# Down-projection weight sums by adding DMAs, the norm factor multiplied on VectorE, and a new order of VectorE's and SyncE's queues in a two-layer encoder

## The chip, the cores and the metric

The kernel runs on one core of a Trainium2 chip. The metric is the device time of one execution in microseconds (us). The kernel before was run three times, and its median is compared with the median of the changed kernel. One further execution was profiled; the rows below are from it.

## The reference, cut to what matters

Two layers work on x of 512 tokens by 1024 features. Each layer has a token mixer and a gated feed-forward part with a short convolution. All of it is float32.

```python
def conv_ffn(h, w_up, conv_w, conv_b, w_down):
    u = h @ w_up
    gate, up = u[..., :D_FF], u[..., D_FF:]          # D_FF = 2816
    gp = jnp.pad(gate, ((0, 0), (CONV_W - 1, 0), (0, 0)))
    conv = conv_b + sum(conv_w[i] * gp[:, i:i + S] for i in range(3))
    return (jax.nn.silu(conv) * up) @ w_down

for i in range(2):
    h = rmsnorm(x, mix_norm[i])
    x = x + (swa_sink_attention(h, ...) if i == 0 else gla(h, ...))   # each ends with "@ w_o"
    x = x + conv_ffn(rmsnorm(x, ffn_norm[i]), ...)
return rmsnorm(x, final_norm)
```

## The kernel before, in words

**Three matmuls for one.** A float32 product is made of three fast ones: each operand is split into a high part (ScalarE rounds it, XH, WH, DH, AH) and a low part (VectorE subtracts: XL, WL, DL, AL), and TensorE adds high·high, high·low and low·high. So each weight tile costs one ScalarE copy and one VectorE subtraction ("the low") before TensorE may use it.

**Up phase.** The feed-forward part of a layer goes over its 22 tiles of D_FF in two chunks, of 6 and of 5 pairs of tiles. A tile takes two units of 24 matmuls (128x512, line L444): the gate into PSUM bank 0 or 2, the values into bank 1 or 3. VectorE multiplies the gate with the norm factor R (`evacuate_gate`, L1294), ScalarE and VectorE make the convolution, ScalarE the SiLU, GpSimd multiplies the SiLU with R (`gate`, L1834), and VectorE multiplies the result with the values in PSUM (`gated`, L1311). Two tiles make one pair of activation blocks: VectorE forms sums (`even_sums`, `odd_sums`), ScalarE the high parts AH, VectorE the low parts AL.

**Down phase.** After each chunk the down projection is done by a 2x2 block scheme with seven products instead of eight (Z1, W11, W12, Z2, Z4, Z3, W22). Four rounds, n to n+3, make two output tiles each; the four down phases of the kernel are 28 products each. A product is 18 matmuls (128x256, L497) in a 6-pair chunk and 15 in a 5-pair chunk. Its weights are either loaded (W11, W12, W22) or sums of loaded ones: Z1 = W21 + W22, Z3 = W21 + W11, Z2 = Z1 + W11, Z4 = Z2 + W12. In round n, Z1 and Z3 are loaded as W21 into `DRAW["Z1"]` and `Z3RAW`, and GpSimd adds W22 and W11 by an accumulating DMA (`add_quarter`, L1839). In the later rounds W21 and W22 are loaded into RAW21 and RAW22 and VectorE adds them: `sum_z1` (L1356), `sum_z3` (L1363); `sum_z2` is L1374, `sum_z4` L1385.

**Order.** Every engine has its instructions in one queue that is written out by hand, and waits on semaphores at its head. VectorE's queue in a down phase (`down_rounds`) is a row of lows (`weight_lo`, L1348), sums, and takes (`take_...`, L1393), which add a finished product from PSUM to X. TensorE waits for both: a product needs its low (`down_lo`), and the next product into the same bank needs the take of the last one (`x_taken`): Z2 that of W11, Z4 that of Z1, Z3 that of Z2, W22 that of Z3.

In the second chunk of the first layer the next layer's input is prepared as tiles of X are completed: `x_tile` on ScalarE (XH and the square), `x_lo` on VectorE (L1277), and the sum of squares on GpSimd (`sum_square`, L1824). At the end of a mixer, an output projection's units go into X (`x_add`, L1284), then `x_lo`, then the low of a weight unit further on (`lo_unit`, L1260). Z4, Z3 and W22 share memory with weight slots 2 and 3. RW (gated activations) and GS (the gate) are free during a down phase.

Of the kernel before, what the change touches and what calls it, by code (L numbers as in the profile page):

```python
# [31 lines left out]
P = 128  # L32
# [58 lines left out]
def trunk(nc, xT, gains, w_qkv, sinks, rel_bias, w_o, w_bin, w_ga, w_gate, b_norm, w_bo, w_up, conv_w, conv_b,  # L91
          w_down0, w_down1, onehot, ident, causal, causal_pair, out, bias_rows):
    with ExitStack() as ctx:
# [81 lines left out]
        RAW21 = place("RAW21", [P, PAIRS[0] * P], at=place_at[0] - 32 * TH)  # L175
        RAW22 = place("RAW22", [P, PAIRS[0] * P], at=place_at[0] - 20 * TH)
        GS = place("GS", [P, 2, T + 2])
        end_ffn = place_at[0]
# [73 lines left out]
        silu_ready, slr_ready, ah_ready, al_ready = sem("silu_ready"), sem("slr_ready"), sem("ah_ready"), sem("al_ready")  # L252
# [12 lines left out]
        plain = {name: sem(f"plain_{name}") for name in ("Z1", "Z3", "W11", "W12", "W22")}  # L265
        raw21_landed, raw22_landed = sem("raw21_landed"), sem("raw22_landed")
        added = {name: sem(f"added_{name}") for name in ("Z1", "Z3")}
        summed = {name: sem(f"summed_{name}") for name in ("Z1", "Z2", "Z3", "Z4")}
# [33 lines left out]
        def _(sp):  # L302
# [24 lines left out]
            def load_21(n):  # L327

                sp.dma_start(RAW21[:, 0:down_cols(n)], quarter(n, "W21")).then_inc(raw21_landed, 16)

            def load_22(n):

                sp.dma_start(RAW22[:, 0:down_cols(n)], quarter(n, "W22")).then_inc(raw22_landed, 16)

            def load_up(layer, chunk):

                u0, n = UP[layer], 4 * (2 * layer + chunk)
                first, last = 2 * F0[chunk], 2 * (F0[chunk] + 2 * PAIRS[chunk])
                load_all(u0, w_up[layer], first + (SLOTS if chunk else 0), last - SLOTS)
                sp.dma_start(DRAW["Z1"][:, 0:down_cols(n)], quarter(n, "W21")).then_inc(plain["Z1"], 16)  # L340
                sp.dma_start(Z3RAW[:, 0:down_cols(n)], quarter(n, "W21")).then_inc(plain["Z3"], 16)
                load_down(n, "W11")
                load_down(n, "W12")
                for j in range(last - SLOTS, last):
                    load(u0 + j, w_up[layer, j])
                sp.wait_ge(unit_done, u0 + last)
                load_down(n, "W22")
                sp.wait_ge(t_ready, FT * layer + F0[chunk] + 2 * PAIRS[chunk])
                load_21(n + 1)
                sp.wait_ge(al_ready, AL_LAYER * layer + AL_COUNT[chunk] + 2 * PAIRS[chunk] + 1)  # L350
# [80 lines left out]
        def _(pe):  # L431
# [426 lines left out]
        def _(act):  # L858
# [64 lines left out]
            def weight_hi(n, name):  # L923

                if name in ("Z1", "Z3") and n % 4 == 0:
                    act.wait_ge(added[name], 16 * (n // 4 + 1))
                elif name in ("Z1", "Z3"):
                    act.wait_ge(summed[name], later(n))
# [4 lines left out]
                if name == "Z3":  # L933
                    act.wait_ge(*((unit_done, chunk_end(n)) if n % 4 == 0 else (down_done, COUNT[n - 1, "Z3"])))
                c = slice(0, down_cols(n))
                raw = DRAW[name] if name != "Z3" else RAW22 if n % 4 else Z3RAW
                nc.scalar.copy(DH[name][:, c], raw[:, c]).then_inc(down_hi[name], 1)  # L937

            def up_steps(layer, chunk):
# [22 lines left out]
                odd_step(pairs - 2)  # L962
                hi_unit(u0 + 4 * pairs - 1)
# [284 lines left out]
        def _(dve):  # L1248
# [101 lines left out]
            def sum_z1(n):  # L1350

                dve.wait_ge(raw21_landed, 16 * later(n))
                dve.wait_ge(raw22_landed, 16 * later(n))
                dve.wait_ge(down_done, COUNT[n - 1, "Z1"])
                c = slice(0, down_cols(n))
                tt(DRAW["Z1"][:, c], RAW21[:, c], RAW22[:, c], ALU.add).then_inc(summed["Z1"], 1)  # L1356

            def sum_z3(n):

                dve.wait_ge(summed["Z1"], later(n))  # L1360
                dve.wait_ge(plain["W11"], 16 * (n + 1))
                c = slice(0, down_cols(n))
                tt(RAW22[:, c], RAW21[:, c], DRAW["W11"][:, c], ALU.add).then_inc(summed["Z3"], 1)  # L1363

            def sum_z2(n):

                if n % 4:
                    dve.wait_ge(summed["Z1"], later(n))
                    dve.wait_ge(down_done, COUNT[n - 1, "Z2"])
                else:  # L1370
                    dve.wait_ge(added["Z1"], 16 * (n // 4 + 1))
                dve.wait_ge(plain["W11"], 16 * (n + 1))
                c = slice(0, down_cols(n))
                tt(DRAW["Z2"][:, c], DRAW["Z1"][:, c], DRAW["W11"][:, c], ALU.add).then_inc(summed["Z2"], 1)  # L1374
# [43 lines left out]
            def up_steps(layer, chunk):  # L1418
# [3 lines left out]
                def odd_step(i):  # L1422
# [4 lines left out]
                    even_lo(layer, chunk, i)  # L1427
                    lo(4 * i + (u0 + 6), 2)

                evacuate_gate(layer, f0, 0)  # L1430
                lo_unit(u0 + 3)
                convolve(layer, f0, 0)
                lo_unit(u0 + 4)
                with dve.Fori(0, pairs - 2, 1) as i:
# [14 lines left out]
                sum_z2(n)  # L1449
# [560 lines left out]
```

## Time and profile before

| what | value |
|---|---|
| median of 3 runs | 1113.72 us (1111.28 to 1113.85) |
| the profiled execution's own time | 1112.34 us |
| its span in the profile | 1110.5 us |
| TensorE (PE) busy, share of the span | 1078.2 us, 97% |
| VectorE (DVE) | 765.6 us, 69% |
| ScalarE (ACT) | 490.3 us, 44% |
| GpSimd (POOL) | 158.5 us, 14% |
| granted TensorE clock, mean | 0.995 |

The profile shows one execution. Busy shares are means over stages that have different limits. TensorE's matmuls overlap, so a busy TensorE is read better from how many matmuls start in a stretch than from its busy time.

### The profile page before, as it was taken

To read this page: it belongs to the slowest core of one execution; us is meant where nothing else is said; L and a number is where in the kernel's file an instruction comes from. 1 tells how busy PE (TensorE), PEld (TensorE's weight loads), DVE (VectorE), ACT (ScalarE), POOL (GpSimd) and SP (SyncE) were. 2 spreads that over 40 slices of the span, in tenths; PEclk is the share of its full clock that TensorE was granted. 3 is DMA by queue.
4 is the path that set the end of the run, shared out by engine and by line. 5 is a ranking of instruction groups with operands and counts; after the bars stand their busy time and mean duration, and the time that the engine had idled before them with its cause. 6 is when DMAs were issued, how large, how long until landed. Compare 5 with 4: busy or idle time off the path is not lost.

```text
span 1110.5 us, 15662 instructions
## 1 busy us (share of the span) xinstructions
PE 1078.2 (97%) x5896; PEld 919.9 (83%) x5896; DVE 765.6 (69%) x1061; ACT 490.3 (44%) x755; POOL 158.5 (14%) x126
## 2 busy tenths in 40 slices
PE   6999999999999999989999999999999999999986
PEld 5888778888999888879788888878888999888886
DVE  4588666676986565998343656866676986565986
ACT  6366554443433334445652245444443433434442
POOL 6100030112000112012020221030112000112012
PEclk9999999999999999999999999999999999999998
DMA  6512032225242224241222211132225242224232
GB/s 193 157 59 74 22 112 95 94 94 169 88 146 100 95 95 154 73 141 64 76 77 95 81 52 58 59 112 95 94 94 171 86 155 92 95 94 155 72 117 88
DMA packets 39704, 112.38 MB, mean 101 GB/s; under 512 B 4769, under 2 KB 9537, under 8 KB 39650
## 3 DMA queue, kind: packets, MB, share of 16 engines
q1 hardware_dynamic: 34592, 106.45, 28.2%
q0 software_dynamic: 1152, 2.88, 1.6%
q10 hardware_dynamic: 3906, 2.31, 1.1%
q8 instruction: 36, 0.59, 0.2%
q14 instruction: 18, 0.15, 0.0%
HBM read 108.21 MB, written 2.88 MB: 100 GB/s over the span
## 4 chain that ended last, share of the span: by engine, by line
PE 43%; DVE 6%; ACT 2%; issue 1%; DMA 1%; POOL 0%; DVEq 0%; ACTq 0%; POOLq 0%
PE PS L444 33%; PE PS L497 6%; DVE WL L1260 1%; DVE DL_Z L1348 1%; PE PS L744 1%; ACT WH L863 1%; DVE DL_W L1348 1%; DVE X L1789 0%; PE PS L776 0%; PE PS L763 0%; DVE X L1393 0%; ACT SQ L893 0%; PE PS L747 0%; DVE DRAW_Z L1385 0%; DMA RAW<-w_down 0%
## 5 line engine op out<-in xcount | busy, mean ns | idle before, releaser
L444 PE MATMUL PS<-XH,WH 128*128 128x512 f32 x992 | 394.3, 397 | 8.7 <-DVE XL L1277 8.6
L444 PE MATMUL PS<-XH,WL 128*128 128x512 f32 x992 | 387.4, 391 | 0.0
L444 PE MATMUL PS<-XL,WH 128*128 128x512 f32 x992 | 387.1, 390 | 0.0
L444 PEld LDWEIGHTS PS<-XH,WH 128*128 128x128 f32 x992 | 186.9, 188 | 52.5 <-issue 11.4
L1260 DVE TENSOR_TENSOR WL<-WRAW,WH 128x1024 fp32r<-128x1024 f32 x137 | 193.4, 1412 | 51.5 <-ACT WH L863 50.8
L444 PEld LDWEIGHTS PS<-XL,WH 128*128 128x128 f32 x992 | 187.1, 189 | 39.2 <-issue 1.7
L444 PEld LDWEIGHTS PS<-XH,WL 128*128 128x128 f32 x992 | 186.8, 188 | 39.3
L863 ACT CAST WH<-WRAW 128x1024 fp32r<-128x1024 f32 x137 | 142.4, 1043 | 156.3 <-DMA WRAW<-w_up 99.5
L1834 POOL TENSOR_TENSOR CV<-CV,R 128x512 f32<-128x512 f32 x40 | 62.1, 1553 | 498.7 <-ACT CV L909 498.7
L497 PE MATMUL PS<-AH,DH_Z 128*128 128x256 f32 x352 | 99.5, 283 | 7.9 <-DVE X L1393 7.3
L1294 DVE TENSOR_TENSOR GS<-PS,R 128x512 f32<-128x512 f32 x44 | 30.4, 692 | 110.7 <-PE PS L444 110.5
L497 PE MATMUL PS<-AH,DL_Z 128*128 128x256 f32 x352 | 98.2, 279 | 0.0
L497 PE MATMUL PS<-AL,DH_Z 128*128 128x256 f32 x352 | 98.2, 279 | 0.0
L497 PE MATMUL PS<-AH,DH_W 128*128 128x256 f32 x264 | 73.7, 279 | 3.3 <-DVE X L1393 3.3
L497 PEld LDWEIGHTS PS<-AH,DH_Z 128*128 128x128 f32 x352 | 66.9, 190 | 10.0 <-DVE X L1393 8.5
L903 ACT ACTIVATE CV<-GS,CONVB,CONVW 128x512 f32<-128x512 f32 x44 | 36.0, 819 | 88.7 <-DVE GS L1294 88.7
L497 PE MATMUL PS<-AL,DH_W 128*128 128x256 f32 x264 | 73.2, 277 | 0.0
L497 PE MATMUL PS<-AH,DL_W 128*128 128x256 f32 x264 | 73.1, 277 | 0.0
L937 ACT CAST DH_Z<-DRAW_Z 128x768 fp32r<-128x768 f32 (+1 forms) x48 | 37.5, 782 | 76.7 <-DVE DRAW_Z L1356 49.0
L497 PEld LDWEIGHTS PS<-AL,DH_Z 128*128 128x128 f32 x352 | 66.9, 190 | 0.2
L497 PEld LDWEIGHTS PS<-AH,DL_Z 128*128 128x128 f32 x352 | 66.9, 190 | 0.0
L1824 POOL TENSOR_TENSOR SS<-SS,SQ 128x512 f32<-128x512 f32 x33 | 45.9, 1392 | 104.2 <-ACT SQ L893 101.5
(219 smaller groups left out, 1515.1 us busy)
## 6 DMA issues: line engine op xcount, KB each, us to landing
WRAW<-w_up SPq DMA_DIRECT2D x88, 512.0 KB, 3.2
WRAW<-w_bin SPq DMA_DIRECT2D x24, 512.0 KB, 3.2
DRAW_W<-w_down SPq DMA_DIRECT2D x24, 384.0 KB, 3.7
DRAW_W<-w_down SPq DMA_DIRECT2D x24, 320.0 KB, 3.4
WRAW<-w_qkv SPq DMA_DIRECT2D x11, 512.0 KB, 4.5
RAW<-w_down SPq DMA_DIRECT2D x12, 384.0 KB, 3.0
RAW<-w_down SPq DMA_DIRECT2D x12, 320.0 KB, 2.9
WRAW<-w_o SPq DMA_DIRECT2D x7, 512.0 KB, 3.2
```

What stands on the lines that cost most here:

```text
L444: last = mm(PS[:, bank], w[:, c:c + P], x[:, kb], start=start and n == 0 and w is wh and x is hi, stop=stop and n == len(kbs) - 1 and w is wl)
L497: last = mm(PS[:, bank, 0:TH], w[:, c], act_part[:, kb, x], start=start and kb == 0 and w is DH[name] and act_part is AH, stop=kb == PAIRS ...
L744: mm(PS[:, B4, c], EN[:, h, c], EP[:, h, c], start=True, stop=True)
L863: nc.scalar.copy(WH[s][:], WRAW[s][:]).then_inc(hi_ready, 1)
L903: A(CV[:, par], GS[:, par, 2:T + 2], ACT.Identity, bias=CONVB[:, layer, tile], scale=CONVW[:, layer, tile, 2]).then_inc(c0_ready, 1)
L937: nc.scalar.copy(DH[name][:, c], raw[:, c]).then_inc(down_hi[name], 1)
L1260: tt(WL[s][:], WRAW[s][:], WH[s][:].bitcast(F32), ALU.subtract).then_inc(lo_ready, 1)
L1294: tt(GS[:, par, 2:T + 2], PS[:, 2 * par], R[:], ALU.mult).then_inc(unit_evac, 2)
L1348: tt(DL[name][:, c], raw[:, c], DH[name][:, c].bitcast(F32), ALU.subtract).then_inc(down_lo[name], 1)
L1824: nc.gpsimd.tensor_tensor(SS[:], SS[:], SQ[:, par], ALU.add).then_inc(ss_ready, 1)
L1834: nc.gpsimd.tensor_tensor(CV[:, j], CV[:, j], R[:], ALU.mult).then_inc(slr_ready, 1)
```

## The change

- The sums Z1 and Z3 of the later three rounds are no longer made on VectorE. W21 is loaded twice, into two of four new tiles WSUM0 to WSUM3 (on the memory of RW and GS), and GpSimd adds W22 or W11 to them by an accumulating DMA, as it did in the first round alone.
- SyncE's loads stand in another order and wait for other things.
- GpSimd's multiplication of the SiLU with R is gone. VectorE multiplies the values in PSUM with R (`values`), and then, in place, with the SiLU (`gated`).
- At the end of an up phase and in the four rounds VectorE's lows, sums and takes stand in another order. The six `x_lo` of the first layer's second chunk all stand in the last round; before, four stood in the second and third.
- At the end of both output projections the low of a weight unit stands between `x_add` and `x_lo` instead of behind `x_lo`.

TensorE's order of products and units is the same. The core of the diff:

```diff
-        RAW21 = place("RAW21", [P, PAIRS[0] * P], at=place_at[0] - 32 * TH)
-        RAW22 = place("RAW22", [P, PAIRS[0] * P], at=place_at[0] - 20 * TH)
+        sums_at = place_at[0] - 32 * TH
         GS = place("GS", [P, 2, T + 2])
+        WSUM = [place(f"WSUM{i}", [P, PAIRS[0] * P], at=sums_at + 4 * i * PAIRS[0] * P) for i in range(4)]
...
+        def with_sum(n, name):
+            if n % 4 == 0:
+                return DRAW["Z1"] if name == "Z1" else Z3RAW
+            return WSUM[((3, 1) if name == "Z1" else (0, 2))[n % 2 == 0]]
...
+            def load_21(n, name):
+                sp.dma_start(with_sum(n, name)[:, 0:down_cols(n)], quarter(n, "W21"))\
+                    .then_inc(first_half[name, n % 2], 16)
...
+                sp.wait_ge(conv_ready, FT * layer + F0[chunk] + 2 * PAIRS[chunk])
+                load_21(n + 1, "Z1")
                 sp.wait_ge(unit_done, u0 + last)
                 load_down(n, "W22")
-                sp.wait_ge(t_ready, FT * layer + F0[chunk] + 2 * PAIRS[chunk])
-                load_21(n + 1)
-                sp.wait_ge(al_ready, AL_LAYER * layer + AL_COUNT[chunk] + 2 * PAIRS[chunk] + 1)
-                load_22(n + 1)
...
             def weight_hi(n, name):
-                if name in ("Z1", "Z3") and n % 4 == 0:
-                    act.wait_ge(added[name], 16 * (n // 4 + 1))
-                elif name in ("Z1", "Z3"):
-                    act.wait_ge(summed[name], later(n))
+                if name in ("Z1", "Z3"):
+                    act.wait_ge(added[name, n % 2], 16 * (n // 2 + 1))
...
+            def values(layer, m, par):
+                dve.wait_ge(unit_done, UP[layer] + 2 * m + 2)
+                tt(RW[:, 3 * par:3 * par + 2], halves(PS[:, 2 * par + 1]), halves(R[:]), ALU.mult)\
+                    .then_inc(value_ready, 1)
+
             def gated(layer, m, par):
...
-                dve.wait_ge(unit_done, u + 2)
-                dve.wait_ge(slr_ready, FT * layer + m + 1)
...
-                tt(RW[:, 3 * par:3 * par + 2], halves(PS[:, 2 * par + 1]), halves(CV[:, par]), ALU.mult)                    .then_inc(gated_ready, 1)
+                dve.wait_ge(value_ready, FT * layer + m + 1)
+                dve.wait_ge(silu_ready, FT * layer + m + 1)
+                rows = RW[:, 3 * par:3 * par + 2]
+                tt(rows, rows, halves(CV[:, par]), ALU.mult).then_inc(gated_ready, 1)
...
             for m in range(6):
                 x_add(A_O + m, m, m % 4)
+                if m >= 2:
+                    lo_unit(A_O + 3 + m)
                 x_lo(1, m)
-                if m >= 1:
-                    lo_unit(A_O + 4 + m)
...
-                def gate(m, j):
-                    pool.wait_ge(silu_ready, m + (FT * layer + 1))
-                    nc.gpsimd.tensor_tensor(CV[:, j], CV[:, j], R[:], ALU.mult).then_inc(slr_ready, 1)
...
+                    for m in range(n, n + 3):
+                        add_quarter(m, "Z1")
+                        add_quarter(m, "Z3")
                     if chunk:
+                        sum_square(st + 1, 0)
+                    add_quarter(n + 3, "Z1")
+                    if chunk:
+                        sum_square(st + 1, 1)
+                    add_quarter(n + 3, "Z3")
```

The built order shows three places. First VectorE at the end of the first layer's second up phase and into round 0 of its down phase (RW are the gated activations, AL their lows, DL a weight's low, X the tile that a take adds to); before:

```order
L1460 TENSOR_TENSOR CV_91<-CV_91,R_86 128x512 [waits silu_ready]
L1311 TENSOR_TENSOR RW_116<-PS,CV_91 128x512 [waits slr_ready,unit_done]
L1323 TENSOR_TENSOR RW_116<-RW_116 128x256 [waits gated_ready]
L1324 TENSOR_TENSOR RW_116<-RW_116 128x256
L1326 SCALAR_TENSOR_TENSOR RW_116<-RW_116 128x256 [waits nt2_ready]
L1339 TENSOR_TENSOR AL_115<-RW_116,AH_114 128x512 [waits ah_ready]
L1341 TENSOR_TENSOR AL_115<-RW_116,AH_114 128x768 [waits ah_ready]
L1393 TENSOR_TENSOR X_85<-X_85,PS 128x256 [waits down_done] x2
```

and now:

```order
L1315 TENSOR_TENSOR RW_116<-PS,R_86 128x512 [waits unit_done]
L1323 TENSOR_TENSOR RW_116<-RW_116,CV_91 128x512 [waits silu_ready,value_ready]
L1335 TENSOR_TENSOR RW_116<-RW_116 128x256 [waits gated_ready]
L1336 TENSOR_TENSOR RW_116<-RW_116 128x256
L1338 SCALAR_TENSOR_TENSOR RW_116<-RW_116 128x256 [waits nt2_ready]
L1351 TENSOR_TENSOR AL_115<-RW_116,AH_114 128x512 [waits ah_ready]
L1387 TENSOR_TENSOR X_85<-X_85,PS 128x256 [waits down_done]
L1351 TENSOR_TENSOR AL_115<-RW_116,AH_114 128x768 [waits ah_ready]
L1359 TENSOR_TENSOR DL_Z2_79<-DRAW_Z2_80,DH_Z2_78 128x640 [waits down_hi_Z2]
L1387 TENSOR_TENSOR X_85<-X_85,PS 128x256 [waits down_done]
```

The take of W11 now stands between the two halves of the last low, and the low of Z2, which stood ahead of this piece, stands behind them.

Second, VectorE in round 1 of the same down phase; before:

```order
L1348 TENSOR_TENSOR DL_Z2_79<-DRAW_Z2_80,DH_Z2_78 128x640 [waits down_hi_Z2]
L1393 TENSOR_TENSOR X_85<-X_85,PS 128x256 [waits down_done]
L1348 TENSOR_TENSOR DL_Z4_64<-DRAW_Z4_65,DH_Z4_63 128x640 [waits down_hi_Z4]
L1277 SCALAR_TENSOR_TENSOR XL_50<-X_85,GAIN_96,XH_49 128x512 [waits xh_ready]
L1356 TENSOR_TENSOR DRAW_Z1_74<-RAW21_117,RAW22_118 128x640 [waits down_done,raw22_landed,raw21_landed]
L1393 TENSOR_TENSOR X_85<-X_85,PS 128x256 [waits down_done]
L1277 SCALAR_TENSOR_TENSOR XL_50<-X_85,GAIN_96,XH_49 128x512 [waits xh_ready]
L1393 TENSOR_TENSOR X_85<-X_85,PS 128x256 [waits x_taken,down_done]
```

and now:

```order
L1359 TENSOR_TENSOR DL_Z4_64<-DRAW_Z4_65,DH_Z4_63 128x640 [waits down_hi_Z4]
L1387 TENSOR_TENSOR X_85<-X_85,PS 128x256 [waits down_done]
L1359 TENSOR_TENSOR DL_Z3_67<-WSUM0_118,DH_Z3_66 128x640 [waits down_hi_Z3]
L1387 TENSOR_TENSOR X_85<-X_85,PS 128x256 [waits down_done]
L1387 TENSOR_TENSOR X_85<-X_85,PS 128x256 [waits x_taken,down_done]
L1359 TENSOR_TENSOR DL_W22_70<-DRAW_W22_71,DH_W22_69 128x640 [waits down_hi_W22]
```

The two `x_lo` and the sum Z1 no longer stand ahead of the take of W11 (the first of the two takes that follow one another now, and the one behind the sum before); the low of Z3 does.

Third, SyncE's queue from the end of that up phase (DRAW are weight quarters that are used as they are); before:

```order
L325 DMA DRAW_W22_71<-w_down1 128x640 [waits unit_done]
L329 DMA RAW21_117<-w_down1 128x640 [waits t_ready]
L333 DMA RAW22_118<-w_down1 128x640 [waits al_ready]
L325 DMA DRAW_W11_77<-w_down1 128x640 [waits down_done]
L325 DMA DRAW_W12_83<-w_down1 128x640 [waits down_done]
L329 DMA RAW21_117<-w_down1 128x640 [waits summed_Z3]
L333 DMA RAW22_118<-w_down1 128x640 [waits down_lo_Z3]
```

and now:

```order
L332 DMA WSUM3_121<-w_down1 128x640 [waits conv_ready]
L328 DMA DRAW_W22_71<-w_down1 128x640 [waits unit_done]
L328 DMA DRAW_W11_77<-w_down1 128x640 [waits down_done]
L328 DMA DRAW_W12_83<-w_down1 128x640 [waits down_done]
L332 DMA WSUM0_118<-w_down1 128x640 [waits al_ready]
L332 DMA WSUM1_119<-w_down1 128x640
L332 DMA WSUM2_120<-w_down1 128x640
L332 DMA WSUM3_121<-w_down1 128x640 [waits down_lo_Z1]
```

The load for round 1's Z1 goes out ahead of the end of the up phase. The one for its Z3 and both for round 2 go out together once W12 of round 0 is done.

## Rows read from the trace of the kernel before

**Rows 1.** The page's first part: busy time of each engine, share of the span, instructions.

```profile
PE 1078.2 (97%) x5896; PEld 919.9 (83%) x5896; DVE 765.6 (69%) x1061; ACT 490.3 (44%) x755; POOL 158.5 (14%) x126
```

**Rows 2.** Windows: from:to and length, each engine's busy time, then clock, DMA share, GB/s.

```profile
core 0: us, PE busy (x) PEld busy (x) DVE busy (x) ACT busy (x) POOL busy (x), PEclk, DMA share, GB/s
292.71:351.60 58.89, 58.00 (x506) 57.61 (x504) 48.94 (x74) 22.13 (x28) 0.00 (x0) 1.00 0.41 135
460.41:517.13 56.72, 51.08 (x421) 49.99 (x420) 51.51 (x80) 26.88 (x41) 7.39 (x6) 0.97 0.38 121
875.78:934.59 58.81, 57.99 (x506) 57.71 (x505) 48.75 (x74) 22.19 (x28) 0.00 (x0) 1.00 0.41 135
1043.40:1095.01 51.61, 47.76 (x406) 46.73 (x405) 43.73 (x72) 23.09 (x36) 7.49 (x6) 1.00 0.33 103
321.00:351.60 30.60, 30.60 (x273) 30.60 (x271) 22.96 (x35) 10.61 (x13) 0.00 (x0) 1.00 0.35 117
503.52:517.13 13.61, 13.61 (x122) 13.61 (x121) 11.98 (x18) 7.09 (x11) 2.59 (x2) 1.00 0.20 64
499.00:501.00 2.00, 2.00 (x12) 2.00 (x11) 2.00 (x4) 0.63 (x1) 0.00 (x0) 0.50 0.77 309
160.07:166.59 6.52, 5.89 (x26) 4.24 (x24) 3.66 (x5) 4.12 (x6) 2.57 (x2) 1.00 0.23 80
743.03:749.65 6.62, 5.89 (x25) 4.24 (x23) 3.67 (x5) 2.94 (x5) 2.57 (x2) 1.00 0.24 79
205.67:227.43 21.76, 21.76 (x97) 18.02 (x96) 14.86 (x18) 8.79 (x11) 3.20 (x2) 1.00 0.28 96
```

**Rows 3.** Timeline of TensorE, second down phase: start, length, instruction, [idle before <-releaser].

```profile
466.36 0.38 PE L497 MATMUL PS<-AH,DH_Z 128*128 128x256 f32 x1 [0.48 <-DVE X L1393]
...
482.03 0.38 PE L497 MATMUL PS<-AH,DH_Z 128*128 128x256 f32 x1 [1.61 <-DVE X L1393]
...
496.67 0.38 PE L497 MATMUL PS<-AH,DH_Z 128*128 128x256 f32 x1 [2.47 <-DVE X L1393]
```

**Rows 4.** Timeline of VectorE, second down phase, round 1.

```profile
478.92 0.74 DVE L1277 SCALAR_TENSOR_TENSOR XL<-X,GAIN,XH 128x512 fp32r<-128x512 f32 x1
479.94 1.70 DVE L1356 TENSOR_TENSOR DRAW_Z<-RAW,RAW 128x640 f32<-128x640 f32 x1 [0.28 <-issue]
...
481.90 0.74 DVE L1277 SCALAR_TENSOR_TENSOR XL<-X,GAIN,XH 128x512 fp32r<-128x512 f32 x1
```

**Rows 5.** Timeline of VectorE, end of the second up phase and round 0.

```profile
461.17 0.69 DVE L1460 TENSOR_TENSOR CV<-CV,R 128x512 f32<-128x512 f32 x1
...
464.68 0.96 DVE L1341 TENSOR_TENSOR AL<-RW,AH 128x768 fp32r<-128x768 f32 x1 [0.30 <-ACT AH L978]
465.56 0.75 DVE L1393 TENSOR_TENSOR X<-X,PS 128x256 f32<-128x256 f32 x2
466.22 0.82 DVE L1348 TENSOR_TENSOR DL_Z<-DRAW_Z,DH_Z 128x640 fp32r<-128x640 f32 x1
466.95 0.82 DVE L1348 TENSOR_TENSOR DL_Z<-Z3RAW,DH_Z 128x640 fp32r<-128x640 f32 x1
```

**Rows 6.** Timeline of VectorE, end of the first output projection.

```profile
158.76 0.68 DVE L1284 TENSOR_TENSOR X<-PS,X 128x512 f32<-128x512 f32 x1
160.23 0.75 DVE L1277 SCALAR_TENSOR_TENSOR XL<-X,GAIN,XH 128x512 fp32r<-128x512 f32 x1 [0.79 <-ACT XH L892]
161.69 1.54 DVE L1260 TENSOR_TENSOR WL<-WRAW,WH 128x1024 fp32r<-128x1024 f32 x1 [0.71 <-ACT WH L863]
```

**Rows 7.** DMA issues, two stretches: tiles, queue, count, size, median us to landing.

```profile
DRAW_Z<-w_down POOLq DMA_DIRECT2D x1, 320.0 KB, 4.6
Z3RAW<-w_down POOLq DMA_DIRECT2D x1, 320.0 KB, 5.8
...
RAW<-w_down SPq DMA_DIRECT2D x3, 320.0 KB, 2.9
```

**Rows 8.** Timeline of GpSimd: an adding DMA's issue, and a sum of squares.

```profile
440.49 0.87 POOL L1839 DMA_DIRECT2D DRAW_Z<-w_down  x1 [0.64 <-POOL CV L1834]
...
479.69 1.27 POOL L1824 TENSOR_TENSOR SS<-SS,SQ 128x512 f32<-128x512 f32 x1 [3.50 <-ACT SQ L893]
```

More of the change, by code:

```diff
@@ L264, in trunk @@
         t_ready, nt2_ready, gated_ready = sem("t_ready"), sem("nt2_ready"), sem("gated_ready")
[L265 to L268, printed above, removed]
+        plain = {name: sem(f"plain_{name}") for name in ("W11", "W12", "W22")}
+        first_half = {(name, r): sem(f"first_half_{name}_{r}") for name in ("Z1", "Z3") for r in range(2)}
+        added = {(name, r): sem(f"added_{name}_{r}") for name in ("Z1", "Z3") for r in range(2)}
+        summed = {name: sem(f"summed_{name}") for name in ("Z2", "Z4")}
         down_hi = {name: sem(f"down_hi_{name}") for name in PRODUCTS}
@@ L366, in load_round @@
                     load_down(n + 1, "W12")
-                if r < 2:
-                    sp.wait_ge(summed["Z3"], later(n + 1))
-                    load_21(n + 2)
+                if r == 0:
+                    layer, chunk = n // 8, n // 4 % 2
+                    sp.wait_ge(al_ready, AL_LAYER * layer + AL_COUNT[chunk] + 2 * PAIRS[chunk] + 1)
+                    load_21(n + 1, "Z3")
+                    load_21(n + 2, "Z1")
+                    load_21(n + 2, "Z3")
+                if r == 1:
+                    sp.wait_ge(down_lo["Z3"], n + 1)
+                    load_21(n + 2, "Z3")
                 if src is not None and r == 2:
@@ L1346, in weight_lo, with sum_z2 @@
                 c = slice(0, down_cols(n))
-                raw = DRAW[name] if name != "Z3" else RAW22 if n % 4 else Z3RAW
+                raw = with_sum(n, name) if name in ("Z1", "Z3") else DRAW[name]
                 tt(DL[name][:, c], raw[:, c], DH[name][:, c].bitcast(F32), ALU.subtract).then_inc(down_lo[name], 1)
[L1350 to L1360, printed above, removed]
+            def sum_z2(n):
+                dve.wait_ge(added["Z1", n % 2], 16 * (n // 2 + 1))
+                if n % 4:
+                    dve.wait_ge(down_done, COUNT[n - 1, "Z2"])
                 dve.wait_ge(plain["W11"], 16 * (n + 1))
                 c = slice(0, down_cols(n))
[L1363 to L1374, printed above, removed]
+                tt(DRAW["Z2"][:, c], with_sum(n, "Z1")[:, c], DRAW["W11"][:, c], ALU.add).then_inc(summed["Z2"], 1)
             def sum_z4(n):
@@ L1448, in up_steps @@
                 odd_lo(layer, chunk, kb - 1)
-                sum_z2(n)
-                weight_lo(n, "Z1")
+                values(layer, f, 0)
                 weight_lo(n, "W11")
@@ L1476, in down_rounds @@
                 take_z4(n)
+                weight_lo(n, "W22")
+                weight_lo(n + 1, "W11")
                 sum_z4(n + 1)
-                weight_lo(n + 1, "W11")
-                weight_lo(n, "W22")
                 for m in (n + 1, n + 2):
@@ L1526, in down_rounds @@
                     lo_unit(next_unit)
+                if st is not None:
+                    x_lo(st, 4)
                 take_z3(m)
+                if st is not None:
+                    x_lo(st, 5)
                 if next_unit is not None:
```

128 lines of the change are left out of this document (61 added, 67 removed).

## The prediction

> **What bounds the kernel now.** The page gives TensorE 97% busy and VectorE 69% [rows 1], which hides where time goes. So I counted matmuls in windows. In 321.00:351.60 TensorE never waits: 15 products of 18 matmuls in 30.60 us, 2.04 each. In 503.52:517.13 eight products of 15 take 13.61, 1.70 each [rows 2]. At that pace the four down phases would last 57.1, 47.6, 57.1 and (27 products in that stretch) 45.9 us; they last 58.89, 56.72, 58.81 and 51.61 [rows 2]. So they lose 1.8, 9.1, 1.7 and 5.7, together 18.3. In the up phases nothing is lost: four units in 21.76, 5.44 each [rows 2]. Only the first unit of each feed-forward part is late: 6.52 and 6.62 up to the mean-square matmul, 1.1 and 1.2 lost [rows 2]. All that this change can win is therefore 20.6 us, a floor of 1112.3 - 20.6 = 1091.7.
>
> Who is late? TensorE's starts after a gap name VectorE's takes (L1393): 1.61 us at 482.03, 2.47 at 496.67, 0.48 at 466.36 [rows 3]. A take is only 0.33 from start to start (two in 0.66, 465.56 to 466.22) [rows 5]; it is late because VectorE's queue is long. In the second down phase VectorE is busy 51.51 of 56.72 [rows 2]. At the wait of 482.03, the queue ahead of the take reads: an `x_lo`, then 0.28 idle, then the sum Z1 with 1.70 us, then a take, then another `x_lo` [rows 4]. The sum is that long because GpSimd's sum of squares starts at 479.69 [rows 8]; a pass of its width takes 0.82 otherwise [rows 5], so such a meeting costs 0.88. After the longest gap the granted clock was 0.50, the 1.2 GHz level, in 499:501 [rows 2]: 12 matmuls started where the full pace gives 18. That loss is inside the 9.1 and goes with the gap.
>
> **The change, part by part.** Durations are of one execution of 1112.34 us, 1.4 below the median of 1113.72.
>
> *A middle round of the second phase.* A 640-wide pass steps by 0.73 (466.22 to 466.95), a take by 0.33 [rows 5], an `x_lo` by about 0.66 (0.74 less the overlap) [rows 4]. Before: 7 lows, 4 sums, 7 takes, 2 `x_lo`: 8.0 + 2.3 + 1.3 = 11.6, and two meetings with GpSimd 1.8: 13.4 us in 7 x 1.70 = 11.9 of TensorE. VectorE is the bound. Now 9 passes and 7 takes: 6.6 + 2.3 + 1.8 = 10.7. TensorE becomes the bound and the waits of rounds 1 and 2 go, if the adding DMAs are in time (below).
>
> *Round 0.* The take of W11 stands ahead of the second half of the last low, and the low of Z2 behind it. Second phase: TensorE starts at 460.41; `values` can run at about 460.7 and the product behind it, where 461.17 was the start of such a pair before [rows 5]; so the sums end some 0.5 earlier, the first half at 463.7. Then VectorE waits for W11, which ends near 464.2 (two products and 0.25 for the signal, an estimate). Take 0.33, second half 0.88 (464.68 to 465.56), low 0.82 [rows 5]: 466.2. TensorE's Z2 began at 466.36 [rows 3]. This wait, 0.7 with its restart, stays. In the 6-pair phases the same chain ends 0.3 after Z2 is due, where there was none. Behind it, without the two sums (1.46), the take of Z3 ends near 473.0 and W22 is due near 473.1: 0.1 left for this.
>
> *Round 3 of the second phase* takes all six `x_lo`: 7 takes 2.3, 5 lows 3.7, six `x_lo` 4.0, two weight lows of about 1.2 (1.54 with GpSimd beside them [rows 6]) 2.4, two meetings 1.8: 14.2 us against 8 x 1.70 = 13.6. With the takes due inside the round I put 1.4; bounds 0.6, and 3.5 if four more `x_lo` meet GpSimd.
>
> *Adding DMAs.* 24 new ones. In the trace one lands 4.6 us after its issue, a second behind it 5.8 [rows 7], and GpSimd stood 0.64 ahead of the first [rows 8]. I take 0.64 + 4.6. A plain load of this size lands in 2.9 [rows 7]. Round 1's Z1, second phase: loaded from about 458.5, landed 461.4, added 466.7; first wanted by `sum_z2` near 468.6: 1.9 to spare. Round 1's Z3: its load is second of four behind W12 (ends 465.7): landed about 470.3 (2.9, and 1.5 for the queue), added 475.6, high part and low to 477.1, take of W11 to 477.5, and Z2 is due at 478.2: 0.7 to spare. Everything behind Z3's low on VectorE, the take of W11 first, waits with it. With 5.8 instead of 4.6 it costs 0.5; I put 0.3 in each 5-pair phase, 0 in the 6-pair ones (2.5 to spare).
>
> The Trainium skill, DMA: Bandwidth & Descriptors, section "Anatomy of one DMA — SWDGE (gpsimd) path", fits such a DMA as 2.0 us plus its bytes at 436 GB/s, an estimate of 2.8 us for 320 KB. The trace has 4.6 and decides; by the page's figure the two terms of 0.3 would vanish and the sum be 0.6 lower.
>
> *R on VectorE.* One more pass of about 0.6 per tile. VectorE is busy 14.86 of 21.76 us for two tiles [rows 2], so two such passes are hidden, and GpSimd's multiplications, which met VectorE, go. Cost 0; without that cover it would be 44 x 0.6 = 26 us. The lows behind `values` are wanted two units later.
>
> *Output projections.* A step of VectorE was 0.68 + 0.79 idle + 0.75 + 0.71 idle + 1.54 [rows 6], 4.5 us. Now the low fills the wait for XH: about 3.0, less than a unit's 5.44, so the last `x_add` follows its unit. That ends at 160.07; add, XH and `x_lo` end by 162.6, and the unit wants tile 7 at 160.07 + 7 x 0.68 = 164.8. Both waits go: 2.2 (bounds 0 and 2.3).
>
> *SyncE.* W11 and W12 no longer stand behind a load that waits for `al_ready` or the low of Z3; they land earlier or as before: 0.
>
> **Sum.** What is left in the phases: first 0.2 restarts + 0.3 + 0.1 = 0.6; second 0.2 + 0.7 + 0.1 + 0.3 + 1.4 = 2.7; third 0.6; fourth 0.2 + 0.7 + 0.1 + 0.3 = 1.3. Won: 1.2 + 6.4 + 1.1 + 4.4 = 13.1, and 2.2 at the projections: 15.3. 1112.3 - 15.3 = 1097.0, and 1098.4 if counted from the median; I say 1097.5.
>
> **Rivals.**
> 1. *Part of it returns.* The waits for sums become waits for adding DMAs at 5.8 to 7 us (1 to 1.7 more in each 5-pair phase), and round 3 overflows to its bound (2.1 more): 4 to 6 us returned, 1101 to 1106. For it: the 0.7 and 0.1 to spare are small. Against: these are only two places per phase.
> 2. *The adding DMAs are starved: slower.* In the trace all eight stand in up phases, where VectorE is a third idle [rows 2]; now 24 stand beside VectorE's densest work, and no run shows that. With landing time L the stalls at Z3's low are 2(L - 5.3) + 2(L - 7.1). They eat the 15.3 at L = 10; at 12 the kernel takes 1113 + 8 = 1121. The nearest row of GpSimd held up by VectorE or the reverse is 0.88 for one meeting [rows 4, 5], which makes L 5.5, not 10. The Trainium skill, SBUF — State Buffer, has this rule in the box on "The DVE blocks DMA trap": GpSimd cannot write descriptors while VectorE runs an operation in a 2-port mode. Its section "Who interferes with whom" excepts `tensor_tensor`, which is what VectorE runs here. No run here shows either.
> 3. *Nothing is won.* The wait for the take is not due to the sums but moves to the next item in the queue, as with Z2 in round 0: 1111 to 1116. Against: 13.4 before and 10.7 now, either side of 11.9.
> 4. *All waits go*: 1092 to 1094.
>
> **How the numbers follow.** Forecast as summed (1094.5 to 1101): 0.62. Rival 1: 0.18. Rival 4: 0.08. More returned than rival 1, still faster (1106 to 1110): 0.03. Rival 3: 0.05. Rival 2 beyond L = 10: 0.04. The range 1093 to 1106 leaves out rivals 2 and 3, the 0.03 and about half of rival 4, 0.16 together. A measurement of this kernel can tell about 0.3%, 3.3 us, from no change: faster 0.91, same 0.05, slower 0.04.
>
> **What would show it.** In the profile after: no gap on L1393 above 1 us in rounds 1 and 2 of the 5-pair phases; those phases near 50.3 and 47.2 instead of 56.72 and 51.61; a gap of some 0.5 ahead of Z2 in round 0, released by Z2's low; first up units of 5.5 to the mean square; clock 1.00 throughout; adding DMAs landing within 6 us. Wrong would be: a low of Z3 or `sum_z2` that waits on a DMA, adding DMAs of 8 us and more, a gap in an up phase, or waits over 2 us in round 3.

## The result, and the profile after

The changed kernel takes 1106.43 us (median of 5 runs, 1105.67 to 1107.48) beside 1113.85 for the kernel before on the same chip: a ratio of 0.9935, 95% interval 0.9919 to 0.9950. It is faster, but by 7.4 us where 16 were forecast, and the time lies 0.4 us outside the forecast range. The profiled execution took 1105.67 us, with a span of 1103.7. The page's first part:

```profile
PE 1076.2 (98%) x5896; PEld 918.8 (83%) x5896; DVE 748.4 (68%) x1079; ACT 491.2 (45%) x755; POOL 122.1 (11%) x110
```

TensorE and VectorE look as before [rows 1], so the difference has to be looked for stage by stage. The same four down phases in windows (columns as in [rows 2]), the stretch behind the second one, and 14 us of the first:

```profile
291.42:351.79 60.37, 59.09 (x505) 58.69 (x504) 43.83 (x68) 23.53 (x30) 5.20 (x6) 1.00 0.60 168
460.64:512.22 51.58, 49.60 (x421) 48.48 (x420) 45.20 (x74) 26.94 (x41) 13.33 (x12) 1.00 0.61 168
870.58:930.23 59.65, 58.49 (x505) 57.77 (x504) 43.72 (x68) 23.17 (x30) 5.22 (x6) 1.00 0.59 169
1039.05:1088.18 49.13, 47.58 (x406) 46.61 (x405) 38.73 (x66) 24.16 (x38) 13.82 (x12) 1.00 0.56 144
...
512.22:517.30 5.08, 4.08 (x18) 2.74 (x16) 3.33 (x5) 4.61 (x6) 2.57 (x2) 1.00 0.27 103
305.00:319.00 14.00, 13.18 (x116) 12.98 (x115) 8.69 (x14) 4.47 (x6) 1.72 (x3) 1.00 0.95 247
```

The 5-pair phases fell from 56.72 to 51.58 and from 51.61 to 49.13, the 6-pair ones rose from 58.89 to 60.37 and from 58.81 to 59.65 [rows 2]. VectorE has 5 to 6 us less to do in each; it is no longer the bound. But in 305:319 the DMA engines are busy for 0.95 of the time, where a whole 6-pair phase had 0.41 before. Here TensorE waits again. Its starts after a gap (timeline, [idle before <-releaser]):

```profile
298.40 0.38 PE L501 MATMUL PS<-AH,DH_Z 128*128 128x256 f32 x1 [0.46 <-DVE X L1387]
...
317.87 0.39 PE L501 MATMUL PS<-AH,DH_Z 128*128 128x256 f32 x1 [0.82 <-DVE X L1387]
...
485.16 0.36 PE L501 MATMUL PS<-AH,DH_Z 128*128 128x256 f32 x1 [0.81 <-DVE DL_Z L1359]
...
516.15 0.51 PE L689 MATMUL PS<-XH,GA 128*128 128x512 f32 x1 [0.58 <-DVE XL L1281]
```

298.40 is Z2 of round 0, as forecast. 317.87 is Z3 of round 1, 485.16 Z1 of round 2: neither stood in the forecast. 516.15 lies behind the second phase, at the start of the next layer. What VectorE (takes are L1387, lows L1359, the sum Z2 L1368) did ahead of the two:

```profile
316.53 0.96 DVE L1359 TENSOR_TENSOR DL_W<-DRAW_W,DH_W 128x768 fp32r<-128x768 f32 x1 [3.10 <-ACT DH_W L941]
317.40 0.41 DVE L1387 TENSOR_TENSOR X<-X,PS 128x256 f32<-128x256 f32 x1
...
483.46 0.83 DVE L1368 TENSOR_TENSOR DRAW_Z<-WSUM,DRAW_W 128x640 f32<-128x640 f32 x1 [1.15 <-DMA DRAW_W<-w_down]
484.20 0.82 DVE L1359 TENSOR_TENSOR DL_Z<-WSUM,DH_Z 128x640 fp32r<-128x640 f32 x1
```

VectorE is idle for 3.10 us, for a weight's high part that ScalarE can't make:

```profile
315.65 0.84 ACT L941 CAST DH_W<-DRAW_W 128x768 fp32r<-128x768 f32 x1 [4.05 <-DMA DRAW_W<-w_down]
```

So the last to come is a plain load, that of W22 for round 1, issued at 308.92; in the second phase it is W11's. DMA issues of two stretches, 308.5:313.2 and then 319.5:330 (count, KB each, median us to landing):

```profile
DRAW_W<-w_down SPq DMA_DIRECT2D x3, 384.0 KB, 6.6
WSUM<-w_down POOLq DMA_DIRECT2D x1, 384.0 KB, 6.8
...
DRAW_W<-w_down SPq DMA_DIRECT2D x3, 384.0 KB, 2.9
WRAW<-w_up SPq DMA_DIRECT2D x1, 512.0 KB, 5.4
WSUM<-w_down POOLq DMA_DIRECT2D x1, 384.0 KB, 4.5
```

The three plain loads of a round land in 2.9 us in round 2 and in 6.6 in round 1, where three adding DMAs, issued at 304.1, 305.5 and 309.1, are in flight with them. An adding DMA with little beside it, issued at 319.89, lands in 4.5, though VectorE is busy all that time. What each kind took of the sixteen DMA engines in 308.5:313.2 (packets, MB, share of the engines' time; q0 are the adding DMAs, q1 SyncE's plain loads):

```profile
q0 software_dynamic: 276, 0.75, 84.8%
q1 hardware_dynamic: 137, 0.38, 21.4%
```

### The profile page after: what moved, and what is told of

It is laid out like the page before. It is cut to its first block, busy times and chain, and to the rows that moved or that the text cites. A ratio compares the mean times of both kernels' runs of the same rounds, so it can differ in the third digit from the quotient of the medians.

```text
span 1103.7 us, 15585 instructions
## 1 busy us (share of the span) xinstructions
PE 1076.2 (98%) x5896; PEld 918.8 (83%) x5896; DVE 748.4 (68%) x1079; ACT 491.2 (45%) x755; POOL 122.1 (11%) x110
## 4 chain that ended last, share of the span: by engine, by line
PE 49%; DVE 2%; DMA 1%; ACT 0%; issue 0%; DVEq 0%
PE PS L448 37%; PE PS L501 8%; DMA DRAW_W<-w_down 1%; PE PS L748 1%; DVE X L1790 0%; PE PS L780 0%; PE PS L767 0%; PE PS L751 0%; PE PS L782 0%; PE PS L700 0%; PE PS L790 0%; PE PS L722 0%; PE PS L709 0%; DVE STD L1732 0%; DVE DL_Z L1359 0%
## 5 line engine op out<-in xcount | busy, mean ns | idle before, releaser
L1264 DVE TENSOR_TENSOR WL<-WRAW,WH 128x1024 fp32r<-128x1024 f32 x137 | 176.1, 1285 | 21.8 <-ACT WH L867 21.1
L1387 DVE TENSOR_TENSOR X<-X,PS 128x256 f32<-128x256 f32 x112 | 46.6, 417 | 32.4 <-PE PS L501 32.3
L941 ACT CAST DH_W<-DRAW_W 128x768 fp32r<-128x768 f32 (+1 forms) x48 | 36.8, 779 | 46.9 <-DMA DRAW_W<-w_down 46.6
L1825 POOL TENSOR_TENSOR SS<-SS,SQ 128x512 f32<-128x512 f32 x33 | 49.8, 1508 | 70.1 <-ACT SQ L897 67.3
```

The costliest lines, as they stand in the source:

```text
L1264: tt(WL[s][:], WRAW[s][:], WH[s][:].bitcast(F32), ALU.subtract).then_inc(lo_ready, 1)
L1387: tt(x, x, PS[:, SETS[n % 2][bank], 0:TH], op).then_inc(x_taken, 1)
L1825: nc.gpsimd.tensor_tensor(SS[:], SS[:], SQ[:, par], ALU.add).then_inc(ss_ready, 1)
```

## The experiments

All times are medians; ratios are to the kernel before on the same chip, with 95% intervals. Where not said otherwise an experiment is the changed kernel with one edit; the edits are shown shortened.

**Two theories.** A: the burst in the DMA engines makes the plain loads late. B: VectorE's queue is still too long in round 1.

```diff
 load_round, r = 0:  load_21(n + 1, "Z3"); load_21(n + 2, "Z1")
-                    load_21(n + 2, "Z3")
 load_round, r = 1:  W22, W11, W12
+                    load_21(n + 1, "Z3"); load_21(n + 2, "Z1")     # were ahead of W22
 load_round, r = 2:  W22
+                    load_21(n + 1, "Z3")                           # was in r = 1
```

> The changed kernel with one edit in SyncE's queue: the loads of W21 for Z3 of round 2, Z1 of round 3 and Z3 of round 3 stand one place later each, behind the plain loads of W22, W11 and W12 of the round before. Theory A (a burst in the DMA queues: up to four loads of W21 and four adding DMAs at once make the plain loads of W22 and W11 in round 1 land in 6 to 7 us instead of 2.9): those two land within 4.5 us, TensorE's stalls at Z3 of round 1 and Z1 of round 2 go in all four phases (1.1, 1.6, 1.5 and 2.0 us with restarts), and the time is 6.2 below that of the changed kernel, near 1100; 1.2 lower still if the slower pace of 0.118 us per matmul in the first phase goes with them. Theory B (VectorE's queue is too long in round 1, whatever the loads do): the stalls stay or move by one product, 1105 to 1107.

Measured: 1109.03 us, 0.9943 (0.9929 to 0.9958). The waits of round 1 went in three of the four phases, and all but 0.4 us of them in the second. But the two 5-pair phases became longer (the last one from 49.13 to 51.1):

```profile
291.25:349.95 58.70, 57.94 (x505) 57.54 (x504) 43.99 (x68) 23.54 (x30) 5.20 (x6) 1.00 0.66 173
458.77:514.05 55.28, 50.15 (x421) 48.68 (x420) 49.10 (x74) 27.34 (x41) 13.82 (x12) 1.00 0.61 156
872.49:930.60 58.11, 57.65 (x506) 57.44 (x504) 43.86 (x68) 23.37 (x30) 5.24 (x6) 1.00 0.66 174
```

There the adding DMAs of 483.1 and 484.9 met the plain loads of round 2, which took 5.8 and 5.7 us, and a sum Z2 at 493.71 took 2.60 us instead of 0.82. A is right about round 1, but the time that it named, near 1100, did not come: this edit made a crowd of its own in round 2.

```diff
-weight_lo(m, "W22"); take_z2(m); sum_z2(m + 1)
+take_z2(m); sum_z2(m + 1); weight_lo(m, "W22")
```

> The changed kernel with one edit in VectorE's queue: in rounds 1 and 2 the low of W22 stands behind the take of Z2 and the sum Z2, where it stood ahead of both. Theory A (late plain loads): only the first of two waits is avoided, since W11 of the next round lands 2 to 3 us behind W22 and the sum Z2, the low of Z1 and the take of Z4 still wait for it; the stall at Z3 of round 1 goes, the one at Z1 of round 2 stays or grows by 0.3 to 0.6; 0.5 to 1.5 won, 1105 to 1106. Theory B (the order of VectorE's queue is the cause): both stalls go, as with the loads moved, near 1100.

Measured: 1112.35 us, 0.9968 (0.9954 to 0.9982). B falls: the wait only moved behind the sum Z2, where VectorE stood idle for W11:

```profile
318.45 0.96 DVE L1368 TENSOR_TENSOR DRAW_Z<-WSUM,DRAW_W 128x768 f32<-128x768 f32 x1 [3.21 <-DMA DRAW_W<-w_down]
```

It grew more than A said: TensorE waited 2.4 us at once, and the product behind that, at a mean granted clock of 0.58, took 1.5 us longer.

**Two other stalls by themselves.**

```diff
 last_lo(layer, chunk, kb, 2, 4)
+weight_lo(n, "Z2")
 take_w11(n)
 last_lo(layer, chunk, kb, 4, 7)
-weight_lo(n, "Z2")
```

> The changed kernel with one edit in VectorE's queue at the end of the up phases: the low of Z2 stands ahead of the take of W11, where it stood two places behind it. If the stall ahead of Z2 in round 0 (0.62, 0.84, 0.62 and 0.84 us and 0.1 for a restart each) is due to that order alone: VectorE is idle for 1.01 and 0.38 us ahead of that take, the low fits in, and 2.9 us are won, near 1103.5. Rival: the queue behind it is as long as before and the stall moves to Z4 or Z3 of the same round: 1106, no change.

Measured: 1106.20 us, 0.9925 (0.9909 to 0.9941). The stall of round 0 went (6-pair) or halved (5-pair). The 6-pair phases became 0.6 and 0.8 shorter (59.82, 58.84), the 5-pair ones 1.0 and 0.3 longer (52.62, 49.42), since the waits of round 1 grew: TensorE came there earlier, and the loads did not. The rival holds, at another place than it named.

```diff
 rounds 1, 2:  +x_lo(st, 2 * (m - 1 - n));  take_w11(m);  +x_lo(st, 2 * (m - 1 - n) + 1);  take_w12(m)
 round 3:      x_lo 4 and 5 alone
```

> The changed kernel with one part undone: two x_lo stand in round 1, two in round 2 and two in round 3, as before the change, where all six stood in round 3. If the six together cost what the trace after shows behind them: the stalls at Z3 and W22 of round 3 go (0.5, 0.3 and restarts, 1.05 together), and with the take of W12 no longer late also 0.9 of the waits for the last x_lo and for the mean square: 2 us won, near 1104.4. Rival: the x_lo in rounds 1 and 2 make the takes there late, as before the change: 1107 or more, with a gap on the take's line in round 2 that is not there now.

Measured: 1106.39 us, 0.9918 (0.9902 to 0.9934). The waits at Z3 and W22 of round 3 and the gap of 516.15 went, one of 0.9 came at Z4, and the wait at Z3 of round 1 grew to 2.2 (the three adding DMAs there took 8.4, 10.0 and 8.7 us). By that wait the second phase as a whole became longer (53.39), so the run does not decide on the 2 us.

**The adding DMAs, not the loads, moved.**

```diff
 # GpSimd
 add Z1(n + 2)
+pool.wait_ge(plain["W12"], 16 * (n + 3))
 add Z3(n + 2); add Z1(n + 3)
+pool.wait_ge(plain["W12"], 16 * (n + 4))
 add Z3(n + 3)
```

> The changed kernel with two waits more in GpSimd's queue: the adding DMA of Z3 for round 2 (and that of Z1 for round 3 behind it) is issued only when the plain load of W12 for round 2 has landed, and that of Z3 for round 3 only when W12 for round 3 has landed. SyncE's loads stand as in the changed kernel. Theory A (adding DMAs in flight at once take the DMA engines away from the plain loads of a round): W22 and W11 in round 1 land within 4.5 us, the stalls of round 1 go as with the moved loads, and none comes in round 2, since the sum Z1 for round 3 is there 2 to 4 us earlier than with the moved loads: 1100 to 1102. Theory C (a round has too much DMA work in all, and a wait taken from one round comes in the next): 1105 to 1109, with a wait of 1 to 2 us between Z2 of round 2 and W11 of round 3 in the 5-pair phases.

Measured: 1108.04 us, 0.9938 (0.9919 to 0.9956). Windows of the first phase and of the stretch that had 0.95, and the second phase:

```profile
291.08:349.19 58.11, 57.65 (x506) 57.44 (x504) 43.81 (x68) 23.09 (x30) 5.24 (x6) 1.00 0.67 173
305.00:319.00 14.00, 14.00 (x126) 14.00 (x125) 11.08 (x18) 6.60 (x8) 1.75 (x3) 1.00 0.78 193
458.00:514.33 56.33, 51.37 (x421) 50.15 (x420) 49.12 (x74) 27.27 (x41) 13.88 (x12) 0.97 0.61 153
```

The plain loads of 308.5:313 land in 3.5 us, and nothing waits in the 6-pair phases but Z2 of round 0. The time is the one that C named. But the new waits of the 5-pair phases, 2.9 us ahead of W22 in round 2 of the one and 2.1 ahead of W22 in round 3 of the other, stand at other places than C said, and VectorE did not wait for a load there. The next runs show what it was.

```diff
 # adds_wait_all: adds_wait, and
+sum_square 0 ahead of the first wait; the low of Z2 ahead of take_w11; x_lo spread; take_z1 ahead of the low of Z3 in round 3
```

> The same two waits, with the low of Z2 ahead of the take of W11 in round 0, two x_lo each in rounds 1, 2 and 3, the take of Z1 in round 3 ahead of the low of Z3, and the first pass of the sum of squares ahead of the first of the two waits. If the gains add: 1101 - 2.0 (round 0) - 2.0 (round 3 and the last x_lo) = 1097. Rival: where no stall ends it, the slower pace of 0.118 us per matmul, in which every down phase starts, goes on, and costs 0.07 per product: up to 1.9 in each 6-pair phase and 1.6 in each 5-pair phase, so 1098 to 1103.

Measured: 1106.22 us, 0.9923 (0.9904 to 0.9942). That is above both forecasts. Of the rival the pace came: the 6-pair phases have no stall at all and last 59.36 us. But waits that neither had are left, in the first 5-pair phase 1.3 us ahead of W22 in round 2 and 2.3 in round 3. At the first of them VectorE, and then GpSimd:

```profile
482.10 0.82 DVE L1379 TENSOR_TENSOR DRAW_Z<-DRAW_Z,DRAW_W 128x640 f32<-128x640 f32 x1
482.83 2.90 DVE L1359 TENSOR_TENSOR DL_W<-DRAW_W,DH_W 128x640 fp32r<-128x640 f32 x1
...
483.07 1.97 POOL L1822 TENSOR_TENSOR SS<-SS,SQ 128x512 f32<-128x512 f32 x1
```

A low of 0.82 takes 2.90: it ends 0.69 after GpSimd's pass (485.04), as if it had begun there. The new waits had pushed the sums of squares, queued behind the adding DMAs, onto VectorE's passes.

**The parts that the prediction put at 0 and at 2.2.**

```diff
-values(...)                                              # VectorE, a pass per tile
+gate(m, j)                                               # GpSimd: CV = CV * R
```

> The changed kernel with one part undone: GpSimd multiplies the SiLU with R again (VectorE only that of a chunk's last tile), and VectorE multiplies the values in PSUM with the result in one pass. If R on VectorE costs nothing, being hidden in the up phases: the time of the changed kernel, 1105 to 1108, with up phases of 108.8 us either way. Rival: VectorE's second pass is not hidden, 0.3 to 0.6 per tile at the end of each chunk, and this kernel is 1 to 3 us faster.

Measured: 1108.11 us, 0.9938 (0.9923 to 0.9953), the same ratio as the changed kernel's (0.9935). R on VectorE costs nothing that can be measured.

```diff
 # the kernel before
 x_add(A_O + m, m, m % 4)
+if m >= 2: lo_unit(A_O + 3 + m)
 x_lo(1, m)
-if m >= 1: lo_unit(A_O + 4 + m)
```

> The kernel before with one part of the change alone: at the end of the two output projections the low of a weight unit stands ahead of x_lo. By the working of the prediction the first units of the two feed-forward parts come 1.1 us earlier each: 2.2 us, a ratio of 0.998, and 5.5 instead of 6.5 us from such a unit's start to the mean square. Rival: no gain, 1.000.

Measured: 1112.54 us, 0.9973 (0.9962 to 0.9984), 3.0 us less than the kernel before, and the interval holds the forecast 0.998; the first unit lasts 5.45 to its mean square (159.93 to 165.38).

**Together.**

```diff
 # squares_early: adds_wait_all, and on GpSimd
 add Z1(n + 2)
+sum_square 0, 1
 wait W12 of round 2
 add Z3(n + 2); add Z1(n + 3)
+sum_square 2, 3
 wait W12 of round 3
 add Z3(n + 3); sum_square 4, 5
 # VectorE, end of the up phase: the low of Z2 ahead of take_w11 in the 5-pair chunks alone
```

> The kernel of adds_wait_all with two edits: in GpSimd's queue the passes of the sum of squares 0 and 1 stand ahead of the first wait for W12 and 2 and 3 ahead of the second (they were pushed behind the waits, where two of them ran back to back and VectorE's pass beside them took 2.7 us instead of 0.8); and the low of Z2 stands ahead of the take of W11 in the 5-pair phases alone. Theory D (what is left in the 5-pair phases are VectorE's passes that stand still while GpSimd sums squares): the gaps ahead of W22 in rounds 2 and 3 (1.3 and 2.3 us) shrink to under 1 together, phases of 58.1, 51, 58.1 and 48.2 us, 1099 to 1101. Theory C (DMA work in all): these gaps stay, 1103 or more.

Measured: 1099.61 us (1096.87 to 1101.22), 0.9861 (0.9842 to 0.9880): faster than both kernels.

```profile
291.41:349.52 58.11, 57.65 (x506) 57.44 (x504) 43.81 (x68) 23.45 (x30) 5.23 (x6) 1.00 0.67 174
458.33:508.06 49.73, 49.36 (x421) 48.88 (x420) 47.31 (x74) 27.77 (x42) 13.13 (x12) 1.00 0.67 174
865.62:923.74 58.12, 57.66 (x506) 57.45 (x505) 43.99 (x68) 23.37 (x30) 5.26 (x6) 1.00 0.65 174
1032.55:1080.61 48.06, 47.85 (x406) 47.65 (x404) 38.38 (x66) 24.53 (x38) 14.10 (x12) 1.00 0.61 147
```

The DMA work is the same as in the changed kernel, and C falls: what counts is when each transfer is in flight, not how much is moved in all. In the 5-pair phases the place of GpSimd's sums of squares is all that differs from adds_wait_all, and the waits ahead of W22 are gone. (The last row ends one matmul ahead of its phase, which lasts 48.2.)

```diff
-tensor_tensor(SS[:], SS[:], SQ[:, par], ALU.add)         # passes 1 to 5
+tensor_tensor(SS[:, 0:2], SS[:, 0:2], SQ[:, par, 0:2], ALU.add)
```

> The kernel of squares_early that leaves out work: in the second chunk of each layer the passes 1 to 5 of the sum of squares add 2 columns instead of 512, so that the mean square is not the reference's. Theory D: without them VectorE never stands still, the 5-pair phases last 48.8 and 46.8 us, 3 to 4 us less than squares_early in all. Theory C: no change against squares_early.

Measured: 1098.34 us, 0.9855 (0.9836 to 0.9873), that of squares_early. D asked for 3 to 4 us less and is wrong as a size: once the sums of squares stand where VectorE has slack, they cost nothing that can be measured.

```diff
-GpSimd: sum_square 0 to 5
+VectorE: sum_square 0 in round 1, 1 and 2 in round 2, 3 to 5 in round 3; x_lo 3 in round 3
```

> The kernel of squares_early with the passes 0 to 5 of the sum of squares in these two phases on VectorE (0.4 to 0.7 us each, 3.9 in all), and x_lo 3 in round 3. Theory D: a pass on GpSimd costs VectorE 1.3 to 2 us where the two meet, so VectorE gains; 1 to 3 us less than squares_early. Rival: VectorE, at 10.5 to 11 us of work in 11.9 of a round, is too full, and its takes come late again: 1 to 2 us more.

Measured: 1100.72 us, 0.9868 (0.9851 to 0.9884). No gain, and the rival's loss does not stand clear of the noise either; the second phase has a new wait of 1.9 us ahead of W22 in round 3.

```diff
 # squares_early, and in the 6-pair chunks too
+weight_lo(n, "Z2") ahead of take_w11(n)
```

> The kernel of squares_early with one edit: the low of Z2 stands ahead of the take of W11 in the 6-pair phases too, which takes away the only stall of TensorE there (0.46 us and a restart of 0.12). Theory E (matmuls of 256 columns come at 0.118 us after the up phase and at 0.113 only after TensorE has once been made to wait): without the stall the slower pace lasts through all 28 products, 2.1 us, and each 6-pair phase is 1.26 us longer although nothing waits: 2.5 us more than squares_early. Rival (a stall is a loss): 1.3 us less.

Measured: 1099.59 us, 0.9864 (0.9848 to 0.9881), no difference in the whole. But the phases show E as it was written. Both 6-pair phases, and a stretch without any wait, first of this kernel and then of squares_early:

```profile
291.23:350.59 59.36, 59.36 (x505) 59.35 (x504) 44.31 (x68) 23.73 (x30) 5.23 (x6) 1.00 0.64 170
866.67:926.03 59.36, 59.36 (x506) 59.36 (x504) 44.57 (x68) 23.75 (x30) 5.24 (x6) 1.00 0.64 170
...
301.00:349.00 48.00, 48.00 (x410) 48.00 (x409) 35.20 (x53) 17.52 (x21) 4.37 (x5) 1.00 0.63 166
```

```profile
301.00:349.00 48.00, 48.00 (x426) 48.00 (x425) 35.65 (x54) 17.53 (x22) 4.37 (x5) 1.00 0.66 169
```

TensorE never waits in either, at clock 1.00, and starts 410 matmuls in 48 us in the one and 426 in the other: 0.117 and 0.113 us each. Taking a stall of 0.46 away made each phase 1.25 us longer. Of these 2.5 us the last phase gives back 1.1, since there squares_early itself runs at the slower pace (47.1 and 48.2 us); the two profiled executions differ by 1.3 (1099.49 and 1098.23), and the medians, over 4 and 5 runs, do not show it.

## Why the prediction was wrong

The sum was 8.5 us too low against the profiled spans (1103.7 against 1110.5 - 15.3 = 1095.2). By its own steps:

- **The step that failed** is the one on *SyncE*, "they land earlier or as before: 0", with the term of *Adding DMAs* beside it (0.3 in each 5-pair phase, 0 in the others). The plain loads of W22 and W11 land in 4.7 to 7.0 us in round 1 of the four phases (6.6 in the first), where 2.9 was taken; W22, the first to be late, has no place in that step at all. It counted when each adding DMA lands, one at a time, and not what several of them do to the plain loads between. What they take, from the page's DMA queues (packets, MB, share of the sixteen engines' span):

```profile
q1 hardware_dynamic: 34592, 106.45, 28.2%
q0 software_dynamic: 4608, 11.54, 6.0%
```

  The lower row are the 32 adding DMAs: 2.1 us of all sixteen engines each. By the upper row 384 KB of a plain load take 1.15. From 302.3 to 309.1 four adding DMAs are issued, 8.3 us of work in 6.8, besides the loads of W21. The adding DMAs themselves landed in 6.2 to 7.1 us in the first phase, against the 6 of the prediction's own sign, but the low of Z3 that the first of them feeds did not wait (309.42, right behind a take); the sum Z2 waited for a DMA, another sign of being wrong, but for a plain one. The waits of round 1, with their restarts, were 1.1, 1.7, 1.5 and 2.0 us, 6.3 in all against 0.6. The first and the fifth experiment take them away, the one by moved loads, the other by held adding DMAs alone: this cause is shown. What the time gains by it is seen only in squares_early, since each of the two brought other waits.
- **Round 0.** 0.3 and 0.7 us were forecast, 0.75 and 0.97 measured, 1.4 more in all. The mechanism was right: the third experiment takes the wait away in the 6-pair phases and halves it in the 5-pair ones.
- **The pace.** The floor counted every product at 2.04. In rounds 2 and 3 of the first phase 13 products ran at 2.12, with no wait: 1.0 us.
- **Round 3** of the second phase: 1.4 forecast, 1.1 measured in the round. What was not foreseen stands behind it: the take of W12 is late, so the last XH and `x_lo` are, and 512.22:517.30 lasts 5.08 where it was 4.05: 1.0.
- **Right:** TensorE's waits of 1.61 and 2.47 ahead of Z2 in rounds 1 and 2 [rows 3] and the half clock went, as the count of 10.7 against 11.9 said. (One of the two `x_lo` of such a round had no part in them: the take of W11, at 481.57, stood ahead of the `x_lo` of 481.90 [rows 4].) R cost 0: up phases of 108.82 and 108.85 us against 108.81, and the seventh experiment. The first units won 1.3 each, 2.6 against 2.2.

These are 5.7 + 1.4 + 1.0 + 1.0, less 0.4 and 0.3: 8.4 of the 8.5 to be explained. Rival 1 came nearest in time (1101 to 1106, 0.4 short), but through other transfers, plain loads instead of adding DMAs, and in all four phases instead of two. Squares_early, without these waits, has phases of 49.73 and 48.2 us where 50.3 and 47.2 were forecast, and the forecast time within its scatter. That fits the working of VectorE's side, but it is no test of it: six `x_lo` in round 3 and other places of the forecast queue are changed there, and the last phase runs at the slower pace.

On what makes the plain loads late, the Trainium skill, DMA: Bandwidth & Descriptors, section "Queues, rings and completion order", says that each DMA engine goes round the queues that it has work for, packet by packet. The trace agrees in that both queues share the engines: 2.9 us for a plain load alone, 6.6 with three adding DMAs in flight, which held 84.8% of the engines' time; no row here shows the order of the packets. Rival 2's rule, that VectorE starves GpSimd of descriptors, is not seen: 4.5 us for 384 KB in the middle of a down phase, 4.6 for 320 KB in an up phase [rows 7].

On the lows that stood still, the Trainium skill, SBUF — State Buffer, section "Who interferes with whom", says that a VectorE instruction with two inputs in SBUF contends with a GpSimd instruction that reads SBUF, and that what they contend for is locked exclusively. The trace agrees: 2.90 us for a pass of 0.82 beside one of 1.97. So the 0.88 that the prediction took for any meeting is what a sum of squares of 1.27, begun 0.25 earlier, cost (the pass ended 0.68 behind it) [rows 4, 8]; this meeting cost 2.1. A difference is that the pass that stood still is recorded as begun 0.24 us earlier.

## What to carry to other kernels

When work moves from an engine to DMAs, add up the DMA engines' time in each stretch as one does for an engine, and ask which small, urgent loads share it; mean utilization (0.60 here) says nothing of 14 us at 0.95. Order the transfers that can wait behind those that can't, by a wait if need be, and then look at what is queued behind that wait. A stall taken away pays only if what it hid, here the next late load or a slower pace, doesn't come out.

## What was not expected of the hardware

Matmuls of 256 columns run at one of two steady paces, 0.113 or 0.117 to 0.118 us, at the same granted clock of 1.00 and with no wait. Each down phase begins at the slower one. A short wait of TensorE mostly ends it (in 16 of the 18 profiled 6-pair phases in which Z2 of round 0 waited, the products behind it ran at 2.04), but it can come back: at 322.08 us in the changed kernel, 4 us behind a restart, a product starts 0.04 late and all that follow run at the slower pace. Over a 6-pair phase it is 2.1 us. What decides between the two is open: in the trace the weight loads simply start at the same slower rate.
